# Attention weights times values as one float32 product per unit

**Profiler page.** One profiled execution on the slowest core, in us unless ns is written; L12 is line 12 of the kernel. 1 busy time (PEld: TensorE's weight loads), 2 busy tenths in 40 slices (PEclk: granted clock), 3 DMA queues, 4 the chain that ended last, 5 costly groups with the idle time before them and its releaser, 6 DMA issues. The chain is left out here.

```text
span 4136.9 us, 46884 instructions
## 1 busy us (share of the span) xinstructions
PE 3564.7 (86%) x15832; PEld 2566.3 (62%) x15833; DVE 1646.0 (40%) x2202; ACT 1557.5 (38%) x2693; POOL 1130.2 (27%) x939
## 2 busy tenths in 40 slices
PE   6999999999688787888878799997499999999980
PEld 5778888888576676766767445454355555555550
DVE  5443000000287888878778134443411111111115
ACT  4563000111356666665665112222133323333336
POOL 5121111111265656556565111120010111010110
PEclk9999999999898898898989899997699999999995
DMA  6112222222301101201200512210565465666828
GB/s 197 46 61 77 76 76 76 71 66 76 86 24 48 48 25 42 54 24 38 56 22 16 200 41 102 101 41 21 198 235 203 181 240 199 240 238 255 305 109 330
DMA packets 239974, 470.02 MB, mean 114 GB/s; under 512 B 22640, under 2 KB 101488, under 8 KB 231536
## 3 DMA queue, kind: packets, MB, share of 16 engines
q1 hardware_dynamic: 221136, 400.14, 28.4%
q0 software_dynamic: 18720, 68.17, 4.4%
HBM read 365.51 MB, written 102.76 MB: 113 GB/s over the span
## 5 line engine op out<-in xcount | busy, mean ns | idle before, releaser
L1029 POOL TENSOR_TENSOR C_att<-C_sig,C_prod 128x512 f32<-128x512 f32 (+2 forms) x320 | 357.5, 1124 | 269.7 <-DVE C_prod L1112 191.3
L332 PE MATMUL B_bank_acc<-h_h_hi,B_w_hi 128*128 128x512 f32 x1376 | 371.2, 392 | 0.0
L332 PE MATMUL B_bank_acc<-h_h_lo,B_w_hi 128*128 128x512 f32 x1376 | 367.8, 389 | 0.0
L332 PE MATMUL B_bank_acc<-h_h_hi,B_w_lo 128*128 128x512 f32 x1376 | 367.8, 389 | 0.0
L1997 PE MATMUL G_bank_g<-w_wg,G_hT 128*128 128x512 f32 x704 | 322.1, 612 | 45.1 <-issue 27.5
L2002 PE MATMUL G_bank_u<-w_wu,G_hT 128*128 128x256 f32 x1408 | 311.1, 379 | 0.0
L2014 PE MATMUL G_bank_y<-w_wd,G_aT 128*128 128x512 f32 x704 | 309.4, 592 | 0.0
L2002 PEld LDWEIGHTS G_bank_u<-w_wu,G_hT 128*128 128x128 f32 x1408 | 267.5, 190 | 55.1 <-issue 21.0
L1112 DVE TENSOR_TENSOR_SCAN C_prod<-C_keep,C_prod 128x513 f32<-128x513 f32 x192 | 299.8, 1562 | 1.0 <-DVE C_be L1230 0.3
L332 PEld LDWEIGHTS B_bank_acc<-h_h_hi,B_w_hi 128*128 128x128 f32 x1376 | 258.3, 188 | 57.0 <-issue 3.8
L332 PEld LDWEIGHTS B_bank_acc<-h_h_hi,B_w_lo 128*128 128x128 f32 x1376 | 258.3, 188 | 53.8
(11 more groups left out here) (342 smaller groups left out, 6696.3 us busy)
## 6 DMA issues: line engine op xcount, KB each, us to landing
w_wg<-in_we_gate_dram SPq DMA_DIRECT2D x32, 2048.0 KB, 10.6
w_wu<-in_we_up_dram SPq DMA_DIRECT2D x32, 2048.0 KB, 15.5
w_wd<-in_we_down_dram SPq DMA_DIRECT2D x32, 2048.0 KB, 20.1
proj_d<-B_cols_area SPq DMA_DIRECT2D x44, 1024.0 KB, 4.4
B_w<-in_w_in_dram SPq DMA_DIRECT2D x44, 512.0 KB, 4.5
E_gates<-proj_d SPq DMA_DIRECT2D x16, 1024.0 KB, 8.0
H_y<-y_d SPq DMA_DIRECT2D x16, 1024.0 KB, 20.5
C_d_qkvT<-proj_d SPq DMA_DIRECT2D x16, 768.0 KB, 4.7
```

Source lines behind the costliest of these rows:

```text
L332: last = nc.tensor.matmul(acc[s][j][:, :], x[s][:, k, :], y[:, k, j * BLK:(j + 1) * BLK], start=(k == 0 and n == 0), stop=(k == KD - 1 and ...
L1029: nc.gpsimd.tensor_tensor(att[s % NATT][:, first:BLK], sig[s % NSIG][:, first:BLK], prod[s % NPROD][:, first + 1:BLK + 1], ALU.mult).then_ ...
```

**Timings so far.**

| quantity | value |
| --- | --- |
| time, median of 3 | 4140.33 us |
| the profiled execution's own time | 4138.7 us |
| its span in the profile | 4136.9 us |
| mean granted TensorE clock | 0.923 |
| TensorE busy | 3564.7 us (86%) |
| VectorE busy | 1646.0 us (40%) |
| ScalarE busy | 1557.5 us (38%) |
| GpSimd busy | 1130.2 us (27%) |

**Computes.**

```python
def block(args):                       # one block of queries
    z = jnp.einsum('bhqd,bhkd->bhqk', qi, k).astype(jnp.float32) * scale
    mask = key_pos[None, :] < q_pos[:, None]
    log_beta = jax.nn.log_sigmoid(z)
    log_keep = jnp.where(mask, jax.nn.log_sigmoid(-z), 0.0)
    later = lax.cumsum(log_keep, axis=3, reverse=True) - log_keep
    a = jnp.where(mask, jnp.exp(log_beta + later), 0.0)
    return jnp.einsum('bhqk,bhkd->bhqd', a.astype(v.dtype), v)
```

**Patch.** The transposed weights are copied once, by ScalarE, as float32 (`attT`), and the values are kept once, as float32 in 64 columns (`vn`). One product per unit takes them and writes 64 rows of the bank. VectorE's low parts of weights and values are gone, and the sum of the bank's halves with them; ScalarE copies the 64 rows to the output tile.

```diff
-        v2 = ph.sb("v2", [P, NT, 2 * SB_DIM], F32R)
-        nil = ph.sb("nil", [P, P], F32R)
-        o_low = ph.sb("o_low", [SB_DIM, BLK])
+        vn = ph.sb("vn", [P, NT, SB_DIM])
+        nil = ph.sb("nil", [P, SB_DIM])
...
-        a_hi, a_lo = ([ph.sb(f"{n}{i}", [P, BLK], F32R) for i in range(NTB)] for n in ("a_hi", "a_lo"))
+        attT = [ph.sb(f"attT{i}", [P, BLK]) for i in range(NTB)]
...
-                        pe.wait_ge(a_split, head * NS + (u + 1 - NTB))
+                        pe.wait_ge(attT_done, head * NS + (u + 1 - NTB))
-                    pe.wait_ge(a_split, head * NS + (u + 1))
+                    pe.wait_ge(attT_done, head * NS + (u + 1))
...
-                    nc.tensor.matmul(bo[:, q0:BLK], v2[:, v_tile, :], a_hi[u % NTB][:, q0:BLK], start=u in I_FIRST, stop=False)
-                    last = nc.tensor.matmul(bo[:, q0:BLK], v2[:, v_tile, :], a_lo[u % NTB][:, q0:BLK], start=False, stop=whole)
+                    last = nc.tensor.matmul(bo[low_rows, q0:BLK], vn[:, v_tile, :], attT[u % NTB][:, q0:BLK], start=u in I_FIRST, stop=whole)
                     if u in I_LAST and not whole:
-                        last = nc.tensor.matmul(bo[:, :], nil[:, :], a_hi[u % NTB][:, :], start=False, stop=True)
+                        last = nc.tensor.matmul(bo[low_rows, :], nil[:, :], attT[u % NTB][:, :], start=False, stop=True)
-                    nc.scalar.activation(a_hi[u % NTB][:, q0:BLK], bt[u % NTB][:, q0:BLK], ACT.Copy).then_inc(a_high, 1)
+                    nc.scalar.activation(attT[u % NTB][:, q0:BLK], bt[u % NTB][:, q0:BLK], ACT.Copy).then_inc(attT_done, 1)
...
-                    nc.scalar.activation(v2[:, half * VT:(half + 1) * VT, 0:SB_DIM], quad(b2[:, :], SB_DIM), ACT.Copy).then_inc(v_high, 1)
+                    nc.scalar.activation(vn[:, half * VT:(half + 1) * VT, :], quad(b2[:, :], SB_DIM), ACT.Copy).then_inc(v_copied, 1)
...
-                            nc.scalar.activation(o_low[:, :], bo[high_rows, :], ACT.Copy).then_inc(o_high, 1)
+                            at = I_LAST[n]
+                            act.wait_ge(o_store[at % 2], head * (16 * NQB // 2) + 16 * (at // 2))
+                            nc.scalar.activation(oT[at % 2][:, :], bo[low_rows, :], ACT.Copy).then_inc(o_copied, 1)
-                def low_part(head, u):
-                    q0 = unit(u)[3]
-                    dve.wait_ge(a_high, head * NS + (u + 1))
-                    nc.vector.tensor_tensor(a_lo[u % NTB][:, q0:BLK], bt[u % NTB][:, q0:BLK], a_hi[u % NTB][:, q0:BLK].bitcast(F32),
-                                            ALU.subtract).then_inc(a_split, 1)
...
-                def v_part(head, n):
...
-                            if c == 0 or more:
-                                v_part(head, c + 1)
...
-                        if more or n + SPLIT < NS:
-                            low_part(head, n + SPLIT)
...
-                        if n in I_LAST:
-                            at = I_LAST[n]
-                            dve.wait_ge(o_high, head * NQB + (at + 1))
-                            dve.wait_ge(o_store[at % 2], head * (16 * NQB // 2) + 16 * (at // 2))
-                            nc.vector.tensor_tensor(oT[at % 2][:, :], bo[low_rows, :], o_low[:, :], ALU.add).then_inc(o_copied, 1)
```

More of the change, by code:

```diff
@@ L616, in phase_mix @@
         bo = ph.bank("o")
[L617 to L621, removed]
+        (q_in, k_in, v_in, q_high, k_high, q_split, k_split, v_trans, v_copied, z_done, keep_done, sig_done, scan_done, att_done,
+         trans_done, attT_done, av_done, o_copied, one_set, turn, store_begun) = (
+            ph.sem(s) for s in ("q_in", "k_in", "v_in", "q_high", "k_high", "q_split", "k_split", "v_trans", "v_copied", "z_done",
+                                "keep_done", "sig_done", "scan_done", "att_done", "trans_done", "attT_done", "av_done", "o_copied", "one_set", "turn", "store_begun"))
         o_store, o_stored = [ph.sem(f"o_store{i}") for i in range(2)], ph.pool_dma_sem("o_stored")
@@ L1206, in body @@
                         stages(delta, n)
-                        if n in I_LAST:
-                            at = I_LAST[n]
-                            dve.wait_ge(o_high, head * NQB + (at + 1))
-                            dve.wait_ge(o_store[at % 2], head * (16 * NQB // 2) + 16 * (at // 2))
-                            nc.vector.tensor_tensor(oT[at % 2][:, :], bo[low_rows, :], o_low[:, :], ALU.add).then_inc(o_copied, 1)
-                nc.vector.tensor_scalar(nil[:, :], ident, 0.0, None, ALU.mult).then_inc(one_set, 1)
+                nc.vector.tensor_scalar(nil[:, :], ident[:, 0:SB_DIM], 0.0, None, ALU.mult).then_inc(one_set, 1)
                 for k in keep:
@@ L1220, in _ @@
                 nc.vector.tensor_tensor(kdec[:, :], gl[:, :], gc[:, :], ALU.subtract).then_inc(s["g_dec"], 1)
-                v_part(0, 0)
                 for b in reversed(range(NQB)):
@@ L1226, in _ @@
                     scan(0, n + SCAN)
-                    if n + SPLIT >= 0:
-                        low_part(0, n + SPLIT)
                 dve.wait_ge(s["g_exp"], 3)
```

**Outcome.** Run time went up by 1.8%.

The kernel after takes 4213.12 us (median of 4 runs, 4210.5 to 4227.59) against 4140.23 us before (4139.75 to 4144.76): +72.9 us, a ratio of 1.0181 with a 95% interval of 1.0157 to 1.0205. The forecast was 4155 us, between 4085 and 4210. The profiled execution took 4212.4 us, its span is 4210.6 us, and its mean granted clock 0.936.

The account below looks back on a forecast made before the run. No single engine was taken to bound the mixing phase; the bound alternates. 109 us of added TensorE work against about 98 us regained, trimmed because GpSimd is partly full, gave net +15 us: 4155 us, 8 times in 10 between 4085 and 4210.

Parts of the forecast that it names:

- Where it acts: Only in the mixing phase, about 1127 to 2281 us, where TensorE and VectorE are almost equally loaded.
- The price of the product: Mixing phase, TensorE: float32 product about 0.94 us against 0.54 us for the pair; 272 full units x 0.40 = +109 us.
- VectorE's relief: Mixing phase, VectorE: the low parts of weights and values and the final sums go, some 210 us of work.
- TensorE's waits on VectorE: Mixing phase: waits of 21 us (low part), 5 us (output sum) and 22 of 74 us ahead of first-level products go.
- The wait for the sigmoids: Mixing phase, TensorE: 20 us of the 69 us wait for the sigmoids are taken back.
- What the relief is worth: Mixing phase: VectorE's relief shows on TensorE's path as shorter waits of 21, 5, 22 and 20 us.
- The clock: Mixing phase: a fuller TensorE gets its clock more often, 0.93 instead of 0.90 on 951 us, some 30 us gained.
- The sum: Whole kernel: about 98 us gained against 109 us added, a little less taken for GpSimd: net +15 us, 4155 us.
- The rival of the prediction: Outside full stretches VectorE's queue sets the pace; half of 200 us idle goes, clock 0.95, about 4090 us; chance faster 0.36.

**Why the prediction was wrong.**

The main cause of the +73 us is TensorE's work: one plain float32 product of weights and values costs it more than the two float32r products that it replaces. With the float32 product alone, while VectorE kept both low parts and everything waited for them, the kernel took 4243.0 us, 103 us more than before. With VectorE's low parts and output sum taken away alone (its relief), and two float32r products per unit as before, it took 4088.3 us, 52 us less. The whole change gave 4213.1 us.

In what follows phase C is the phase of the two mixed branches, from the first to the last product of weights and values; a unit is one turn of its loop, 40 in each of 8 heads, with one product of 512 columns or, in the triangular ones, fewer. TensorE's time in phase C of the profiled executions, in us, with its busy time split by the two levels of the granted clock that each trace records (1.00 and 0.50, which is 2.4 and 1.2 GHz):

| kernel | phase C | busy, full clock | busy, lower clock | idle |
| --- | --- | --- | --- | --- |
| before | 1154 | 753 | 198 | 202 |
| relief alone | 1104 | 754 | 157 | 193 |
| float32 product alone | 1259 | 958 | 145 | 156 |
| the whole change | 1227 | 967 | 118 | 142 |

- **Where it acts: right.** The forecast placed the change in phase C, with TensorE and VectorE equally loaded and the bound alternating. All of the difference is there (1153.5 to 1226.9 us), and both parts of the change moved the time.
- **The price of the product: the step that failed.** The forecast took 0.94 us for a float32 product, from four records in 1.93 us in a later phase, less 0.54 us for the pair, times 272 full units: +109 us. In phase C it is 0.62 us more per full unit, not 0.40. Medians of the starts there at full clock, taken from the timeline wherever TensorE stood nowhere in between:

| transposes, columns of the product | before: first transpose to product, product to next, sum | after | more |
| --- | --- | --- | --- |
| 4, 512 | 0.36, 0.55, 0.91 us | 0.53, 1.00, 1.53 us | 0.62 us |
| 1, 384 | 0.03, 0.43, 0.46 us (the least; the median of the sum is 0.59 us) | 0.20, 0.79, 0.99 us | 0.53 us |
| 4, 256 | 0.38, 0.32, 0.70 us | 0.53, 0.58, 1.11 us | 0.41 us |
| 4, 128 | 0.35, 0.25, 0.60 us (the least) | 0.53, 0.36, 0.89 us (the least) | 0.29 us |

  A head has 28 units of 512 columns and four of each other kind: 28 x 0.62 + 4 x (0.53 + 0.41 + 0.29) = 22.3 us, times 8 is +178 us at full clock (+174 us with the median in the second row). TensorE's busy time agrees in size, though not at one clock: +152 us with the product alone against the kernel before (clock 0.90 to 0.94), and 911 us with the relief alone against 1084 us in the kernel after, +174 us (0.91 to 0.95). Of the 69 us that were missed about 54 us (0.17 us x 320 units) lie between the first transpose and the product; a forecast from the length of the product alone can't see them. The rest is the product itself, 1.00 us in phase C against 0.94 us.
- **VectorE's relief: right as a sum of lengths, too much as time.** Some 210 us of VectorE's work were to go, and all the instructions of that sum left. Its busy time fell by 148 us only, partly since an instruction's record overlaps the next one's (the lengths by themselves add up to 187 us less), partly since what stays got slower: the scans took 416 us in all before and 441 us after.
- **TensorE's waits on VectorE: right in number, for one of them by luck.** 26 us were to go with the low weights and the output sum; 20.8 + 5.2 us became 0.3 + 0.9 us, and the same with the relief alone. Of the wait ahead of the first products of a DeltaNet chunk 22 us were to go with the relief; it went from 78.4 to 55.5 us. But with the relief alone it is still 73.4 us, and with the float32 product alone, and VectorE's work as before, it is 63.9 us. So most of that gain comes with the longer product and not with the relief.
- **The wait for the sigmoids: wrong.** 20 us of it were counted as a gain, from no row. It is 68.3 us after 69.1 us, and with the relief alone it grew to 87.0 us.
- **What the relief is worth: the size nearly right, the way wrong.** The forecast let it act through 68 us of TensorE's waits. Alone it took 9 us off TensorE's idle time (202 to 193 us) and 41 us off its busy time at the lower clock (198 to 157 us). Of the 60 us of idle time that the whole change removed, 47 us go with the float32 product alone. Why the relief shortens the busy time at the lower clock stays open.
- **The clock: right in kind, too small.** 0.93 was expected, 0.95 came. Of +178 us at full clock 133 us are left in the busy time, so about 45 us came back, where 30 us were forecast. The reason given, a fuller TensorE, isn't all of it: TensorE's busy time at the lower clock fell by 53 us with the product alone, but also by 41 us with the relief alone, which gave it no more to do.
- **The sum.** Forecast: 109 - 30 - 68 = +11, given as +15 us. Measured: 178 - 45 - 60 = +73 us. The mis-sized product adds 69 us; the clock gave 15 us more than forecast and the waits 8 us less, which nearly cancel. That the waits' sum came so close is luck, since they shrank for another reason than the one named.
- **The rival of the prediction**, that VectorE's queue sets the pace, half of TensorE's idle time goes, the clock rises to 0.95 and the time falls to 4090 us, did not come. That the relief without the product takes 4088.3 us is the same number by another way: there the idle time went from 202 to 193 us, and the clock from 0.90 to 0.91. With the product in place the relief is worth 4243.0 - 4213.1 = 30 us, not 52 us: 13 us of idle time and 19 us of busy time in the profiled executions. From the other side, the product costs 103 us while VectorE keeps its low parts, and 125 us (4088.3 to 4213.1) when it doesn't.

That the loss came from the new order was tested too. With the copy of the weights in four tiles instead of two ScalarE's wait of 82.5 us for the product went away, and the time was 4226.1 us, not less. With the same kernel in float32r, one product per unit and no low parts at all, the time was 4058.4 us: the type of the operands alone is worth 155 us.

The Trainium skill, page FP8 and Floating Point Precision, section TensorE Precision Notes, says that true FP32 takes four passes through the array. This case's rows lean that way: a product of 512 columns takes 1.00 us from its start to the next in float32, and 0.31 us in float32r in the kernel with one product per unit, though the factor is 3.2 with what surrounds it. The Trainium skill, page TensorE: Matmul & The Clock Gate, section What's actually happening, says that TensorE is throttled by default and that activity releases it. In part this case agrees: the granted clock of phase C went from 0.90 to 0.95 with more work, and to 0.88 in the float32r kernel with less; but it also went to 0.91 with the relief alone and TensorE's work unchanged.

**What to carry to other kernels.**

Price a matmul by the starts around it, from the instruction ahead of it to the one behind it, in the stretch where it will run: the same product in a row of its own kind is cheaper than between others. Where two engines are equally loaded, don't take what the relieved engine gives back from the waits that name it: here 48 us of waits on VectorE were to go, and the relief alone took 9 us off TensorE's idle time and yet 52 us off the kernel. Measure the two parts apart, and don't expect them to add up (+103 and -52 us gave +73 us). Splitting the weights and the values into high and low parts for two float32r products is worth it here even though it loads VectorE with 148 us more: the one float32 product costs 103 us when put in alone, and taking that work off VectorE gives back 30 us of them.

**What the runs showed of the hardware.**

A float32 product behind transposes starts 0.17 us later than a float32r one, whatever the number of transposes (0.36 to 0.53 us behind four, 0.25 to 0.42 us behind three, 0.03 to 0.20 us behind one). Whether that is the load of its matrix or the way in which the trace dates a product of two records stays open; that the two together, from the first transpose to what follows the product, went from 0.91 to 1.53 us shows that the sum is real time.

The relief of VectorE, its subtractions of the low parts taken away, is partly given back by VectorE itself. The scans and GpSimd's multiplications of phase C in the kernel before:

```profile
L1112 DVE TENSOR_TENSOR_SCAN C_prod<-C_keep,C_prod 128x513 f32<-128x513 f32 x188 | 292.3, 1555 | 0.7
L1029 POOL TENSOR_TENSOR C_att<-C_sig,C_prod 128x512 f32<-128x512 f32 x219 | 278.7, 1278 | 180.5 <-DVE C_prod L1112 110.0 <-issue 40.7 <-ACT C_sig L916 29.7
```

With the relief alone:

```profile
L1112 DVE TENSOR_TENSOR_SCAN C_prod<-C_keep,C_prod 128x513 f32<-128x513 f32 x188 | 313.3, 1677 | 18.0 <-ACT C_keep L910 17.3
L1029 POOL TENSOR_TENSOR C_att<-C_sig,C_prod 128x512 f32<-128x512 f32 x219 | 299.9, 1377 | 125.5 <-DVE C_prod L1112 81.5 <-issue 37.4 <-ACT C_sig L914 6.5
```

And with the float32 product alone, where VectorE keeps the subtractions:

```profile
L1112 DVE TENSOR_TENSOR_SCAN C_prod<-C_keep,C_prod 128x513 f32<-128x513 f32 x189 | 288.2, 1525 | 1.0 <-DVE C_be L1230 0.3
L1029 POOL TENSOR_TENSOR C_att<-C_sig,C_prod 128x512 f32<-128x512 f32 x220 | 274.6, 1252 | 237.3 <-DVE C_prod L1112 138.5 <-issue 58.3 <-ACT C_sig L916 40.3
```

With the relief alone the same scan takes 1677 instead of 1555 ns, and the same multiplication 1377 instead of 1278 ns; with the product alone neither slows down (1525 and 1252 ns). In the whole change they take 1620 and 1347 ns, so it goes with the subtractions and not with the product. The Trainium skill, page GPSIMD Engine Reference, section Specifications, lists GpSimd's memory interfaces as shared with VectorE; that both engines slow down together agrees with it. That the subtractions had kept the two apart is argued only.
